# Summing pairs of squared chunks on GpSimd ahead of the norms' TensorE reductions, in a hybrid decoder block

### What is the reference?

```python
def rmsnorm(x, g):
    xf = x.astype(jnp.float32)
    y = xf * lax.rsqrt(jnp.mean(xf * xf, axis=-1, keepdims=True) + EPS)
    return (y * g.astype(jnp.float32)).astype(x.dtype)

def reference(x, ...):                      # x (4, 4096, 1024) float32
    h = rmsnorm(x, norm1_g)                                   # "n1"
    xa, ga, q, k, v, gr, sa, sb = jnp.split(h @ w_in, offsets, axis=-1)
    ...                                     # ya: conv4, gates, linear recurrence; yb: chunkwise retention
    m = jax.nn.sigmoid(sa) * (ya @ w_branch_a) + jax.nn.sigmoid(sb) * (yb @ w_branch_b)
    x = x + m @ w_out
    h2 = rmsnorm(x, norm2_g)                                  # "n2"
    x = x + jnp.square(jax.nn.relu(h2 @ w_ff1)) @ w_ff2
    return rmsnorm(x, norm_f_g)                               # "nf"
```

### What was edited?

For n1 of supertiles 5, 6, 7 and for n2 and nf of supertiles 4, 5, 6, chunks 0 to 5 are squared in float32, GpSimd adds them in pairs and writes the sum as bf16, and TensorE takes three pair sums and the single chunks 6 and 7: five matmuls a norm. The other norms stay at eight. The squares of n1 in the merge start one step earlier, the TensorE order gets new places for the pieces, and GpSimd's order gets three `pair_sum` a norm.

```diff
+def pieces(nm, st):
+    if nm == "n1" and st > NST or nm != "n1" and st < LAST:
+        return ((0, 1), (2, 3), (4, 5), (6,), (7,))
+    return tuple((c,) for c in range(8))
@@ pe_walk: merge
-                    do("nf", st - 1, 7)
+                    do("nf", st - 1, 4)
...
-            if nx and j >= 4:
-                stats("n1", nx, 2 * j - 8, 2 * j - 7)
+            if nx and j in (4, 6):
+                do("n1", nx, j // 2 - 2)
+            if nx and j == 7:
+                stats("n1", nx, 2, 3, 4)
         for j in range(8):
             do("wo", st, j)
-            if j >= 1:
+            if not nx and j >= 1:
                 do("n2", st, j - 1)
+            if nx and j in (3, 5, 7):
+                do("n2", st, j // 2 - 1)
         if nx:
+            do("n2", st, 3)
             do("xa", nx, 0)
-        do("n2", st, 7)
+        do("n2", st, len(pieces("n2", st)) - 1)
@@ pe_walk: f2
-            if z % 4 == 1 and z > 4:
-                do("nf", st, z // 4 - 1)
             if nx is None:
+                if z % 4 == 1 and z > 4:
+                    do("nf", st, z // 4 - 1)
                 continue
+            if z in (10, 18, 26, 29):
+                do("nf", st, (10, 18, 26, 29).index(z))
@@ buffers of the pairs
+    spare = [H[1][:, 2 * i:2 * i + 2, :].rearrange("p a t -> p (a t)").bitcast(F32) for i in range(4)]
...
+    def squared(nm, st, i):
+        u = (nm, st, i)
+        return ("a_sq", single_no[u] + 1) if u in single_no else ("p_sq", pair_no[u] + 1)
+
+    def pair_place(nm, st):
+        return spare[2:4] if nm == "n1" and st == NST + 1 else rl
@@ TensorE: stat
-                q.wait_ge("a_sq", k + 1)
-                pe.matmul(SB_, lhsT=ones, rhs=sqb[:, k % 3, :], start=(c == 0), stop=(c == 7)).then_inc(sems["pe_st"], 1)
+                q.wait_ge(*squared(nm, st, c))
+                pe.matmul(SB_, lhsT=ones, rhs=sqb[:, k % 3, :], start=(c == 0),
+                          stop=(c == len(pieces(nm, st)) - 1)).then_inc(sems["pe_st"], 1)
@@ ScalarE: square
+                if len(parts[i]) == 2:
+                    n = pair_no[nm, st, i]
+                    if i > 0:
+                        q.wait_ge("p_sq", n)
+                    elif nm == "nf":
+                        q.wait_ge("p_hid", 32 * (st - NST) + 32)
+                    elif nm == "n1" and st == NST + 1:
+                        q.wait_ge("p_ya", 4)
+                        q.wait_ge("p_rope", 8)
+                    else:
+                        q.wait_ge("a_sa", 8)
+                        q.wait_ge("p_sq", n)
+                    a.activation(out=pair_place(nm, st)[c % 2], in_=x, func=AF.Square).then_inc(sems["a_pr"], 1)
+                    return
@@ ScalarE: merge
-                    if nx and j >= 2:
-                        square("n1", nx, j - 2)
+                    if nx and j >= 1:
+                        square("n1", nx, j - 1)
                 if nx:
-                    square("n1", nx, 6)
                     square("n1", nx, 7)
@@ GpSimd
+            def pair_sum(nm, st, i):
+                n, k = pair_no[nm, st, i], stat_no[nm, st, i]
+                one, two = pair_place(nm, st)
+                q.wait_ge("a_pr", 2 * n + 2)
+                if k >= 3:
+                    q.wait_ge("pe_st", k - 2)
+                p.tensor_tensor(out=sqb[:, k % 3, :], in0=one, in1=two, op=ALU.add).then_inc(sems["p_sq"], 1)
@@ GpSimd: merge
                     load_blocks(walk_pos["pb", st, j])
+                    if st < LAST and j in (2, 4, 5):
+                        pair_sum("n1", st + 1, (2, 4, 5).index(j))
+                if st < LAST:
+                    pair_sum("n2", st, 0)
                 load_blocks(walk_pos["wo", st, 3])
+                if st < LAST:
+                    pair_sum("n2", st, 1)
+                    pair_sum("n2", st, 2)
                 load_blocks(walk_pos["wo", st, 7])
@@ GpSimd: ffn
                         state_decay(nx, t)
+                        if t >= 1:
+                            pair_sum("nf", st, t - 1)
                         ret_gate(nx, t)
```

More of the change, by code:

```diff
@@ L335, in build_nc @@
             norm_no.setdefault((kind, st), len(norm_no))
+    single_no = {}
+    pair_no = {}
+    for nm, st, i in stat_no:
+        part = pieces(nm, st)[i]
+        (single_no if len(part) == 1 else pair_no)[nm, st, i] = len(single_no if len(part) == 1 else pair_no)
+    def squared(nm, st, i):
[3 more added lines that the diff above has]
+        return spare[2:4] if nm == "n1" and st == NST + 1 else rl
     h_no = {}
@@ L500, in build_nc @@
               "pe_o", "pe_kv", "pe_ty", "pe_sa", "pe_sb", "pe_pa", "pe_pb", "pe_wo", "pe_f1", "pe_f2"]
-             + ["a_sq", "a_ln", "a_rs", "a_xa", "a_tap", "a_gg", "a_v", "a_gr", "a_tr", "a_ti", "a_a", "a_a2", "a_mu",
+             + ["a_sq", "a_pr", "a_ln", "a_rs", "a_xa", "a_tap", "a_gg", "a_v", "a_gr", "a_tr", "a_ti", "a_a", "a_a2", "a_mu",
                 "a_qt", "a_kt", "a_s2", "a_l2", "a_e2", "a_stb", "a_yb", "a_sa", "a_sb", "a_raw", "a_rl", "a_sp"]
@@ L504, in build_nc @@
                 "d_qd", "d_sct", "d_kv", "d_st", "d_rd", "d_t2", "d_pa", "d_pb", "d_wo", "d_f2"]
-             + ["p_cst", "p_h", "p_xcb", "p_um", "p_hs", "p_ya", "p_rope", "p_kdc", "p_st", "p_yb", "p_m", "p_hid"]
+             + ["p_cst", "p_h", "p_sq", "p_xcb", "p_um", "p_hs", "p_ya", "p_rope", "p_kdc", "p_st", "p_yb", "p_m", "p_hid"]
              + ["l_xa0", "l_xa1", "l_xb0", "l_xb1", "l_xc0", "l_xc1", "l_h0", "l_h1", "l_h2", "l_h3", "l_ya", "l_yb", "l_ca", "l_cb", "l_cs", "s_oa", "s_ob"]
@@ L521, in load_x @@
                 if st >= 2:
-                    q.wait_ge("a_sq", stat_no["n1", st - 2, 7] + 1)
+                    q.wait_ge(*squared("n1", st - 2, 7))
                     q.wait_ge("d_h", 8 * h_no["n1", st - 2] + 8)
@@ L786, in square @@
             def square(nm, st, c):
-                k = stat_no[nm, st, c]
+                parts = pieces(nm, st)
+                i = next(n for n, part in enumerate(parts) if c in part)
                 if nm == "n1":
@@ L791, in square @@
                     q.wait_ge("d_wo" if nm == "n2" else "d_f2", 8 * (st - NST) + c + 1)
+                x = xT[st % 2][:, c, :]
+                if len(parts[i]) == 2:
[12 more added lines that the diff above has]
+                    return
+                k = stat_no[nm, st, i]
                 if k >= 3:
                     q.wait_ge("pe_st", k - 2)
-                a.activation(out=sqb[:, k % 3, :], in_=xT[st % 2][:, c, :], func=AF.Square).then_inc(sems["a_sq"], 1)
+                a.activation(out=sqb[:, k % 3, :], in_=x, func=AF.Square).then_inc(sems["a_sq"], 1)
             def norm(nm, st):
@@ L806, in norm @@
                     q.wait_ge("d_one", 5)
-                q.wait_ge("pe_st", stat_no[nm, st, 7] + 1)
+                q.wait_ge("pe_st", stat_no[nm, st, len(pieces(nm, st)) - 1] + 1)
                 tables(LN)
```

### What did one profiled run look like?

How to read it: one execution, slowest core, us unless ns; L and a number is a source line. 1 busy time by engine, 2 the same in 40 slices (tenths; PEclk the granted TensorE clock), 3 DMA queues, 4 the chain that set the end, 5 groups by cost and what they waited for, 6 DMA issues and landing times.

```text
span 1158.0 us, 16058 instructions; the slowest of 8 cores (1147.0 to 1158.0 us)
## 1 busy us (share of the span) xinstructions
PE 1026.6 (89%) x5020; PEld 466.7 (40%) x5120; DVE 506.2 (44%) x748; ACT 496.6 (43%) x786; POOL 422.6 (36%) x442
## 2 busy tenths in 40 slices
PE   3777779566999999999999999999999999979995
PEld 1333334233444444444444444444444444434442
DVE  2668887833464514324746143246551432430002
ACT  3587885453645433233454332334554323133201
POOL 0132246424315973103069731031597210326400
PEclk9888899888999999999999999999999999989998
DMA  7989865982857774447377745573767346459741
GB/s 156 268 204 175 148 119 101 182 145 74 166 130 168 148 139 123 146 165 280 78 174 149 140 116 146 190 256 87 168 146 155 100 146 208 128 100 151 161 125 74
DMA packets 23554, 174.76 MB, mean 151 GB/s; under 512 B 2768, under 2 KB 2896, under 8 KB 4432
## 3 DMA queue, kind: packets, MB, share of 16 engines
q0 software_dynamic: 8640, 73.93, 38.8%
q1 hardware_dynamic: 13680, 91.40, 23.1%
q10 hardware_dynamic: 1152, 8.39, 1.7%
HBM read 231.38 MB, written 27.26 MB: 223 GB/s over the span
## 4 chain that ended last, share of the span: by engine, by line
PE 67%; issue 8%; DMA 7%; ACT 7%; DVE 6%; POOL 4%; DVEq 0%; ACTq 0%; SPq 0%; POOLq 0%
PE psF L736 16%; PE psF L723 14%; PE psP L606 13%; PE psP L615 7%; DMA sb_wring<-wblk 6%; PE psF L714 4%; PE psX L706 2%; PE psY L706 2%; PE psS L597 2%; PE psF L606 2%; ACT L781 1%; PE psF L615 1%; POOL sb_R L1587 1%; DVE sb_hid L1242 1%; POOL sb_hid L1656 1%
## 5 line engine op out<-in xcount | busy, mean ns | idle before, releaser
L723 PE MATMUL psF<-sb_h,sb_wring 128*128 128x512 bf16 x1004 | 233.7, 382 | 11.3 <-ACT sb_rl L1004 4.0
L736 PE MATMUL psF<-sb_hid,sb_wring 128*128 128x512 bf16 x997 | 234.7, 383 | 8.8 <-DMA sb_wring<-wblk 7.0
L606 PE MATMUL psP<-sb_h,sb_wring 128*128 128x512 bf16 x740 | 184.5, 396 | 45.9 <-DVE sb_q_r L1290 17.2
L1656 POOL TENSOR_TENSOR sb_hid<-sb_rl 128x512 bf16<-128x512 f32 x128 | 142.6, 1115 | 160.7 <-ACT sb_rl L1004 160.1
L723 PEld LDWEIGHTS psF<-sb_h,sb_wring 128*128 128x128 bf16 x1024 | 100.0, 98 | 135.9 <-issue 18.3
L736 PEld LDWEIGHTS psF<-sb_hid,sb_wring 128*128 128x128 bf16 x1024 | 98.3, 99 | 121.6 <-issue 13.6
L615 PE MATMUL psP<-sb_wring,sb_h 128*128 128x512 bf16 x562 | 136.7, 382 | 9.6 <-DVE sb_R L1356 3.7
L794 ACT ACTIVATE sb_sqb<-sb_x 128x512 bf16<-128x512 f32 x128 | 77.5, 627 | 153.9 <-DVE sb_x L1371 144.8
L1004 ACT ACTIVATE sb_rl<-psF 128x512 f32<-128x512 f32 x128 | 76.0, 596 | 152.0 <-PE psF L723 127.2
L606 PEld LDWEIGHTS psP<-sb_h,sb_wring 128*128 128x128 bf16 x760 | 75.8, 100 | 144.0 <-issue 63.8
L1371 DVE TENSOR_TENSOR sb_x<-psF,sb_x 128x512 f32<-128x512 f32 x64 | 44.1, 689 | 184.9 <-PE psF L736 149.7
(11 more groups left out here) (180 smaller groups left out, 1231.8 us busy)
## 6 DMA issues: line engine op xcount, KB each, us to landing
sb_wring<-scr SPq DMA_DIRECT2D x69, 1024.0 KB, 6.8
sb_wring<-wblk POOLq DMA_DIRECT2D x51, 1024.0 KB, 9.9
scr<-wblk POOLq DMA_DIRECT2D x15, 1024.0 KB, 15.2
sb_x<-xt SPq DMA_DIRECT2D x10, 1024.0 KB, 15.3
outT<-sb_x ACTq DMA_DIRECT2D x8, 1024.0 KB, 5.9
scr<-sb_wring SPq DMA_DIRECT2D x3, 1024.0 KB, 15.4
sb_x<-xt POOLq DMA_DIRECT2D x2, 1280.0 KB, 8.0
sb_x<-xt SPq DMA_DIRECT2D x4, 512.0 KB, 7.5
```

The lines of the kernel that those rows point to most:

```text
L606: ins = pe.matmul(out, lhsT=w3[:, c, cols], rhs=h1(st)[:, c, :], start=(c == 0), stop=(c == 7))
L723: ins = pe.matmul(out, lhsT=w3[:, c, (u % 4) * 128:(u % 4 + 1) * 128], rhs=H[1][:, c, :], start=(c == 0), stop=(c == 7))
L736: ins = pe.matmul(out, lhsT=w3[:, f, :], rhs=hid[:, f, :], start=(f == 0), stop=(f == 31))
L1656: p.tensor_tensor(out=hid[:, u, :], in0=rl[u % 2], in1=rl[u % 2], op=ALU.mult).then_inc(sems["p_hid"], 1)
```

### How fast was the old version?

| | |
|---|---|
| time, median of 3 runs | 1159.45 us (1159.15 to 1162.96) |
| the profiled execution, its own time / span of its slowest core | 1159.53 us / 1158.0 us |
| spans of the 8 cores | 1147.0 to 1158.0 us |
| granted TensorE clock, mean by core | 0.962 to 0.966 |
| busy: TensorE matmul, VectorE, ScalarE, GpSimd | 89%, 44%, 43%, 36% |
| chain of waits: TensorE, issue, DMA, ScalarE, VectorE, GpSimd | 67%, 8%, 7%, 7%, 6%, 4% |
| `stat` matmuls in the span | 128 (8 for each of 16 norms) |

### Faster or slower?

The edit hardly moved the run time (-0.29%).

The changed kernel took 1157.41 us (median of 14 runs) against 1160.16 us for the kernel before beside it; the ratio is 0.9971 with a 95% interval of 0.9962 to 0.9981, that is 3.4 us less (2.2 to 4.4). (The medians include a few executions in which the cores of one die ran at a lower granted clock; the ratios leave them out.) The profiled execution took 1155.04 us, the fastest of the fourteen, with a span of 1153.5 us on its slowest core.

What follows compares the result with a forecast made beforehand. TensorE was taken to bound the touched stretches; of at most 5.8 us, n2's 0.65, n1's 0.45 and nf's 0.43 us make 1.5 us a supertile, 4.6 us over three: 1155.0 us, range 1151.8 to 1158.8.

Steps and rivals of the forecast that it cites:

- The likeliest of the three outcomes: Whole kernel: faster by over 0.3%, chance 0.59; within 0.3% had 0.31, slower by over 0.3% had 0.10.
- The main cause: Stretches the change touches: TensorE bounds them; removing 27 norm matmuls of 0.216 us brings at most 5.8 us directly.
- The second norm (n2): Among the output products: keeps the gain of all three removed matmuls, 0.65 us a supertile.
- The first norm (n1): Among the branch products: 0.45 us a supertile, limited by VectorE emptying psX and GpSimd's last merge sum.
- The draw forecast for GpSimd at the end of the merge: Merge's end: six GpSimd operations take 7.6 us against some 7 us of branch products; a draw, included in 0.45 us.
- The final norm (nf): Second feed-forward products: only two matmuls a supertile, before the gate's retention product, count: 0.43 us; later ones are lost.
- the wait for the weight block: After a retention gate, TensorE idles 2.23 us for GpSimd's block; matmuls saved between gate's product and wait are lost.
- The counter-forecast: Merge's end and weight load: pair sums delay each 1.27 us in three supertiles, 7.6 us lost against 4.6 won: 1162.5 us.

### Why was the prediction nearly right, and which term was mis-sized?

The forecast was 1155.0 us, 4.5 us less than before; 3.4 us less (2.2 to 4.4) was measured, inside the forecast range. The likeliest of the three outcomes, faster by over 0.3%, was just missed: the change brought 0.29% (0.19 to 0.38). The main cause is the one that the forecast named. TensorE bounds the stretches that the change touches, and 27 norm matmuls of 0.216 us are gone, 5.8 us of TensorE time. The stretches of the trace that hold these matmuls, without the one in which TensorE waits for a weight block, are shorter by 6.0 us in sum, on all eight cores alike.

Two pairs of kernels show this. In one, GpSimd issues that weight block ahead of the operation that held it up, a retention gate, so that TensorE no longer waits for it: the kernel before then takes 1149.8 us and the changed one 1145.0 us, 4.8 us less, and 6.0 us less in the sum of the stretches. In the other, with the early issue kept, each pair sum's matmul is issued twice, so that a norm has eight again while squares, GpSimd sums and order stay: the kernel takes 1149.0 us, 4.0 us more, and the stretches get back 4.8 of the 6.0 us, on all eight cores. The differences of the times are near their noise; those of the stretches are not. What is left, 1.2 us in the stretches, comes with the rest of the change (order, earlier squares, pairs).

That the total came out so near is in part luck. The changed kernel with its matmuls doubled, but the weight block still late, took 1155.8 us, no longer than the changed kernel itself (1157.4 and 1158.1 us): the wait moves the total by as much as the matmuls do.

Point by point, for one supertile:

- The second norm (n2), among the output products, was put at 0.65 us, three matmuls. It gave 0.79 us: 0.96 us from the first to the last output product (13.48 to 12.52 us; four of six matmuls there are gone), less 0.17 us behind it, where one more now stands. The extra over four times 0.216 us is the wait of the first norm matmul for the first square: that matmul took 0.32 us of the chain of waits before, the later ones 0.21 to 0.22 us, and it no longer stands there.
- The first norm (n1), among the branch products, was put at 0.45 us: three matmuls less what TensorE loses anyway because it waits for VectorE to read psX. It gave 0.46 us in supertiles 5 and 6 and 0.70 us in supertile 4; why more there is open. The draw forecast for GpSimd at the end of the merge came: from the last branch product to the first output product it is 2.72 us in both kernels.
- The final norm (nf), among the second feed-forward products, was put at 0.43 us: a matmul saved behind the retention gate's product only lengthens the wait for the weight block. The three gave 0.65 us up to output chunk 5: 0.43 us ahead of that point, as forecast, and 0.22 us behind it, which is indeed lost: GpSimd issues the block for chunk 6 at 7.91 us after the residual addition of chunk 3, on every core of both kernels, so TensorE only arrives 0.22 us earlier at the same issue.
- The counter-forecast, that the pair sums would hold GpSimd's queue 1.27 us late and cost 7.6 us, did not happen. That constant 7.91 us and the unchanged 2.72 us show it. Where GpSimd idled 9.09 us ahead of the gate it now idles 3.8 us.

Summed from these stretches over three supertiles the gain is about 5.3 us: 1.6 from n1, 2.4 from n2, 1.3 from nf, which is the 6.0 us less the 0.65 us that are lost in the wait. The very end of the kernel gives 0.3 us back (from the last residual addition to the end 13.68 to 13.97 us on the median core; the last square starts 0.3 us later after it). With the final norm alone back in eight pieces the end took 13.68 us again, so it comes with that norm's part of the change; how is open.

The term that was mis-sized is the wait for the weight block. The forecast put its change at nothing: it counted with the 2.23 us of one core and supertile, and only asked what is saved ahead of it. It is neither fixed, nor is the idle time all of its cost. From issue to first use the block takes 10.0 to 12.6 us, by core and supertile, and after some of the waits TensorE goes on at half clock for 3.4 us, which costs about 1.7 us more. The stretch with the wait, from the residual addition of output chunk 5 to that of chunk 6, took 9.4 us on average in the kernel before, 9.5 in the first profile of the changed one and 10.3 in the second, against 6.8 us once the load is early. Over 6.78 us in each of three supertiles, that is 5 to 11 us a core in the kernel before and 5 to 15 us in the changed one; over the cores of one execution of either kernel it goes with the time from the first branch product to the end (correlation 0.95 to 0.98), and the slowest core, the one that is timed, is one that has much of it. Two things fit the smaller gain with the wait, 3.4 us against 4.8: the 0.22 us a supertile that are lost in it, 0.65 us in sum, and a movement of the wait itself, 0.3 us more in sum in one profile of the changed kernel (its fastest execution) and 2.7 us more in the other, as the average of the cores. The difference of 3.4 and 4.8 us is itself within the noise of the times.

The same term can explain the run that contradicted the matmul count at first. With the pair matmuls doubled but the load still late the kernel took 1155.8 us, no slower than the changed one, although its stretches ahead of that load's issue are longer by about 3.5 us in sum (1.1 to 1.2 us a supertile). Its three stretches with the wait take 26.7 us a core, against 28.4 and 30.8 in the two profiles of the changed kernel, with 4 clock drops in 24 cases against 5 and 14. That gives back 1.7 or 4.1 us, by one execution each, so only the second profile covers the 3.5 us in full. That the doubled matmuls cost their time once the wait is taken away is shown; why the block lands sooner in one kernel than in another is not. The cores load at the same time and may hold each other up at the memory, but no run here isolates it.

### What carries over to other kernels?

Sum a saving by stretches of the busiest engine, and end the sum at every place where that engine waits for something issued at a fixed point of another queue: what is saved between that point and the wait is lost, and what the wait itself costs may move by more than the saving. A late load is worth looking for first: moving one issue of GpSimd's queue ahead of one operation that waits brought 10 to 12 us here, the 27 matmuls 3 to 5. Where the times of whole kernels are too noisy for a few microseconds, compare stretches on which all cores agree. And before an experiment that adds work back is read, take away the wait that could swallow it.

### What did the runs show of the hardware?

- A wait of TensorE costs more than its idle time when the clock drops behind it: after 2.23 us idle the granted clock was 0.68 over the next 5.35 us, after 3.04 us idle 0.60 over the next 4.20 us; it had been 1.00 (2.4 GHz) ahead of both. A wait of 3.29 us left it at 1.00 (24 matmuls in 5.34 us), one of 2.02 us did not (24 in 7.03 us), so the length of the wait alone does not foretell it.
- A 1 MB weight block loaded from GpSimd's queue, with a cast from float32, needed 10.0 to 12.6 us from issue to first use where TensorE waited for it, in the trace of the kernel before and both of the changed one. The Trainium skill, page "DMA: Bandwidth & Descriptors", section "Anatomy of one DMA — SWDGE (gpsimd) path", gives 2.0 us plus the bytes over 436 GB/s, an estimate of 4.4 us for 1 MB. The traces do not agree, with all eight cores loading and a cast in the way: in the kernel before the median from issue to landing over all 51 loads of this kind is 9.9 us. The measurement decides.
- GpSimd took 27 more operations of 1.27 us without delay to the two steps of its queue on which TensorE waits: the weight block's issue stayed at 7.91 us after the residual addition of chunk 3, and the way from the last branch product to the first output product at 2.72 us. Ahead of the gate the sums took idle time (9.09 us, then 3.8 us).
